# Hybrid three-mixer decoder block on eight cores: four gate units moved into the third mixer's section, its first items loaded and split before the barrier, and the diagonal-block stores issued by ScalarE

## The chip, the cores and the metric

One Trainium2 chip, eight cores. Every core runs the same program on its own inputs: core c computes the 128 output rows number c, and for that works through all rows before them (left-padded with zeros to 1024). The cores don't talk to each other. The metric is the device time of the slowest core, in microseconds.

## The reference, cut to what matters

A decoder block on x (1024 tokens, 1024 channels), float32. Only the part that the change touches is shown in full; the feed-forward layer at the end is plain SwiGLU.

```python
h = rmsnorm(x, norm_mix) * (1.0 + sc_mix) + sh_mix          # sc, sh, gt from silu(c) @ ada_w + ada_b
proj = h @ w_in                                              # q, k, v, gates of three mixers, side by side
y_gla = gla_mixer(...)                                       # o * silu(r)
y_ml  = mlstm_mixer(...)                                     # h * sigmoid(o_raw)
y_gdn = gdn_mixer(qkv, z, a, b, ...)                         # the third mixer, 8 heads of 128

# in gdn_mixer, per head and chunk:
qkv = silu(causal_depthwise_conv(qkv_raw, conv_w))
t_mat = I + tril(beta * k k^T * gamma, -1)
u = triangular_solve(t_mat, v * beta); w = triangular_solve(t_mat, k * beta * exp(cum))
# recurrence over chunks: v_new = u - w S;  o = q_dec S + a_qk v_new;  S = S * decay + k_end^T v_new
return rmsnorm(o, norm_gain) * silu(z)

gates = sigmoid(merge)                                       # one gate per mixer and channel
y = gates[0] * y_gla + gates[1] * y_ml + gates[2] * y_gdn
x = x + gt_mix * (y @ w_out)
x = x + gt_ffn * swiglu(rmsnorm(x, norm_ffn) * (1 + sc_ffn) + sh_ffn)
return rmsnorm(x, norm_final)
```

## The kernel before

The program has three sections with a barrier of all engines between them. Section 1 holds the prologue, the GLA and the mLSTM mixer; section 2 the third mixer (gated DeltaNet) and the gates of the first two; section 3 the output projection and the feed-forward layer. At a barrier all semaphores of the section are cleared (`end_section`). Within a section each engine runs through one list of operations in order, and each takes its own part of an operation (`pe_part`, `act_part`, ... in section 1; `d_pe`, `d_act`, `d_dve`, `d_pool` in section 2). On ScalarE, VectorE and GpSimd (POOL) every step waits for its own end before the next is issued (class `Steps`). SP (SyncE) goes through the same list and issues the DMAs; it waits only for what a load or store needs.

Section 1's list is `plan`. Its tail (line 332 on) holds the last mLSTM heads and between them eight units of the third mixer's gates: for each of four blocks of 256 columns a unit `gate_r` (the z columns) and one `gate_m` (the merge columns). A unit is one load of 1 MB into a RAW slot and sixteen matmul instructions on TensorE (L407); ScalarE and VectorE make gain * z * sigmoid(z) * sigmoid(merge) of the two and keep it in `factor_d`, 1024 columns, used by the heads of section 2 at the very end of each (`d_up`, last chunk). The tail's list is: own1 of head 2, z0, own2 and own0 of heads 2 and 3, m0, ..., z1, own1 of head 3, m1, own2 of head 3, z2, m2, z3, m3.

Section 2's list is `d_plan`. A planner (`interleave`) makes it out of strands: projections, convolutions, the system of each head, the recurrence of each head, the gate jobs, and the modulation. It sets out one operation after the other by the earliest start that fixed costs and weights give, and the result is a fixed list, the same for all engines. The operations that matter here:

- `d_split(i)`: item i (a 128-column block of q, k or v weights, 512 KB, in a ring of four slots) is copied by ScalarE to dw_hi (L1567), and POOL subtracts to dw_lo (L1826). Item i + 2 uses the same dw slot as item i. `d_proj` multiplies (L1435); two PSUM banks take turns, and ScalarE's `d_evac` (L1596, L1593) frees them.
- `g_part`, `g_exp`, `g_fin`: a gate job of 256 columns is four ring loads of 128 columns and 64 matmul instructions (L1447), then ScalarE and VectorE. There are eight jobs (`JOBS`): r and merge of the first mixer, o and merge of the second, four blocks each. Every job is planned with the same pieces and costs.
- `d_blk(h)`: SP stores the 16 x 16 diagonal blocks of the head's matrix to DRAM with eight DMAs (L1907) once VectorE has made the matrix (semaphore kk_read); POOL loads them back with a block per partition (L1835), inverts them in thirty small steps and stores the result (L1849). `d_inv(h)`: SP loads it into xmt (L1914) and VectorE transposes (L1712); the triangular products on TensorE follow (L1513 first), then the head's recurrence: `d_ks`, `d_vn` (ScalarE's v_new, L1655), `d_up`, eight chunks.
- `d_mod`: VectorE accumulates the modulation rows from SP's loads.

In the list, d_blk of head 0 stands behind g_fin of the second job and ahead of d_evac of head 0's second v half; of head 1 behind d_conv of head 2's q (L1609); of head 2 behind d_split(11); of head 3 behind d_query(3); of heads 4, 5 and 6 behind a d_vn (L1655); of head 7 behind d_query(7) (L1651). On POOL, d_split(17) stands right behind d_blk of head 4; its first use is head 6's projection. d_inv stands on VectorE and SP in list order too. Behind the last d_vn of head 7 stand thirteen g_part entries, g_exp and g_fin, d_sum and the last d_up.

At the start of section 2, SP loads four ring slots, ScalarE loads its function table and splits item 0, POOL follows, and TensorE starts.

Of the kernel before, what the change touches and what calls it, by code (L numbers as in the profile page):

```python
# [19 lines left out]
F32 = mybir.dt.float32  # L20
# [5 lines left out]
P = 128  # L26
# [57 lines left out]
def _build(ctx, nc, x, c_col, ada_w, ada_b, norm_mix, norm_ffn, w_in, gla_w_g2, gla_b_g2, gla_b_col, gla_norm,  # L84
           ml_i_bias, ml_f_bias, ml_norm, conv_cols, gdn_a_log, gdn_dt_bias, gdn_norm, w_out, w_ffn_up, w_ffn_down,
           norm_final, real, out):
    sems, section = {}, [ctx.enter_context(ExitStack())]

    def sem(name):
        if name not in sems:  # L90
            sems[name] = section[0].enter_context(nc.semaphore(name))
        return sems[name]
# [57 lines left out]

    RAW_EARLY, RAW_ALL = 3, 6
    RAW = [sb(f"raw{i}", [P, KT, UW]) for i in range(RAW_EARLY)]
    slot1 = here()
# [177 lines left out]

    zm = [unit_op(*o) for o in gates(2, *range(GLA_H))]
    between = [[ml[2][2], ml[3][0]], [ml[2][3], ml[3][1]], [ml[3][2]], [ml[3][3]]]
    tail = [ml[2][1]]
    for n in range(2 * GLA_H):
        tail.append(zm[n])
        tail += between[n] if n < len(between) else []
# [502 lines left out]
    def stream_sp(sp):  # L840
        for u in range(3, len(unit_src)):
            load_unit(sp, u)

    def prologue_pe(pe):
# [232 lines left out]
    with nc.Block() as block:  # L1077
        @block.sync
        def _(sp):
            prologue_sp(sp)  # L1080
            stream_sp(sp)

        @block.gpsimd
        def _(pool):
            step = Steps(pool, "pool_step", sem)
            constants(pool, step)
            for op, a in plan:
                pool_part(pool, step, op, a)

        @block.tensor  # L1090
        def _(pe):
            prologue_pe(pe)
            for op, a in plan[WITHIN:]:
                pe_part(pe, op, a)

        @block.scalar
        def _(act):
            step = Steps(act, "act_step", sem)
            prologue_act(act, step)
            for op, a in plan[WITHIN:]:  # L1100
                act_part(act, step, op, a)

        @block.vector
        def _(dve):
            step = Steps(dve, "dve_step", sem)
            prologue_dve(dve, step)
            for op, a in plan[WITHIN:]:
                dve_part(dve, step, op, a)
# [4 lines left out]
    area["at"] = section0  # L1113
    SLOTS, RING = 2, 4
    LV = len(LEVELS)

    KR, ER = 4, 3
    dw = [[sb(f"dw{i}_{h}", [P, KT, P], F32R) for h in ("hi", "lo")] for i in range(SLOTS)]
    ring = [sb(f"ring{i}", [P, KT, P]) for i in range(3)]
    WIN = P + GDN_TAPS  # L1120
# [82 lines left out]
    G_PIECE = 4  # L1203
    JOBS = [(kind, j) for kind in range(2) for j in range(4)]

    def gate_column(g, q):
        kind, j = JOBS[g]
        base = (COL["gla_r"], COL["ml_o"])[kind] if q < 2 else COL["merge"] + kind * D
        return base + j * UW + q % 2 * P
# [62 lines left out]
    def recurrence(h):  # L1272
        for c in range(NT):
# [4 lines left out]
            else:  # L1278
                if h == GDN_H - 1:
                    yield "d_sum", dict(), [(DVE_, 1.1)], [("d_up", h - 1), ("g_fin", len(JOBS) - 1)]  # L1280
                yield "d_up", dict(h=h, c=c), [(PE_, 0.6), (ACT_, 1.2), (DVE_, 0.8)], [("d_up", h - 1)]

# [276 lines left out]
    def d_act(act, step, op, a):  # L1559
# [68 lines left out]
        elif op == "d_weights":  # L1628
            act.wait_ge(sem("d_w"), 2 * h + 2)
            for c in range(NT):  # L1630
                step(A(a_t[:, h % 2, c], a_t[:, h % 2, c], ACT.Exp, bias=gc[:, h % KR, 0, c:c + 1]),
                     "d_we" if c == NT - 1 else None)
        elif op == "d_keys":
            if h >= ER:
# [30 lines left out]
    def d_dve(dve, step, op, a):  # L1665
# [92 lines left out]
        elif op == "g_exp":  # L1758
# [3 lines left out]
            dve.wait_ge(sem("g_exp"), g + 1)  # L1762
            if kind == 0:
                step.turn(dve.tensor_copy(g_num[:], banks[t % 2][:, 0:UW]), t)
            else:
                step.turn(dve.memset(g_num[:, 0:1], 0.0), t)
# [3 lines left out]
        elif op == "g_fin":  # L1770
# [4 lines left out]
            step(tt(g_exp[:, 0:UW], g_exp[:, 0:UW], g_exp[:, UW:], ALU.add), "g_sum")  # L1775
            if kind == 0:
                step(tt(y_sum[:, cols], y_sum[:, cols], g_num[:], ALU.mult))
# [110 lines left out]
    with nc.Block() as block:  # L1888
        @block.sync
        def _(sp):  # L1890
            for e in range(RING):
                load_ring(sp, e)
            for i in range(MOD_SLOTS):
                load_mod(sp, i)
            for op, a in d_plan:

                if op == "d_split" or (op == "g_part" and a["k0"] == 0):
                    e = RAW_OF[("item", a["i"]) if op == "d_split" else ("gate", a["g"], a["q"])]
                    if RING <= e + RING - 1 < len(RAW_OF):
                        ring_free(sp, e - 1)  # L1900
                        load_ring(sp, e + RING - 1)
                elif op == "d_blk":
                    h = a["h"]
                    sp.wait_ge(sem("kk_read"), 2 * h + 2)
                    for n in range(N_BLK):
                        rows = slice(n * INV, n * INV + INV)
                        sp.dma_start(blk_dram[0, h % 2, :, n].rearrange("c s t -> s c t"), a_t[rows, h % 2, :, rows]) \  # L1907
                            .then_inc(sem("blk_out"), 16)
                elif op == "d_inv":
# [22 lines left out]
        def _(pool):  # L1932
            step = Steps(pool, "pool_step2", sem)
            step(pool.memset(conv_in[:, 0:GDN_TAPS - 1], 0.0), "pad")
            step(pool.memset(pm[:], 0.0), "pm_zero")
            for op, a in d_plan:
                d_pool(pool, step, op, a)
# [7 lines left out]
        def _(act):  # L1945
            step = Steps(act, "act_step2", sem)
            nc.scalar.preload_act_table_set("natural_log_exp_and_others")
            for op, a in d_plan:
                d_act(act, step, op, a)
# [340 lines left out]
```

## Time and profile before

| | us |
|---|---|
| two timed runs | 1125.58 and 1162.38 (median 1143.98) |
| profiled execution | 1111.52 |
| its span on the slowest core (7) | 1109.8 |
| spans of the eight cores | 1096.5 to 1109.8 |
| TensorE busy on core 7 | 988.8 (89%) |
| section 2, first matmul to last gate matmul | 433.27 to 953.64 |

A time in the profile counts from the first instruction of the core. Busy time of TensorE also counts matmuls at the lower granted clock, so a stretch can be full and still slow; the granted clock is given beside it. A wait is put down to the engine that released it last.

### The profile page before, as it was taken

The page shows a single profiled execution, that of the slowest core. Times are in us where ns is not written, and L with a number is a line of the kernel's source. Part 1 is how long each engine was busy: PE and PEld are TensorE (multiplying, and loading weights), DVE is VectorE, ACT ScalarE, POOL GpSimd, SP SyncE. Part 2 cuts the span into 40 slices and gives each one's busy share as a digit, 9 for nine tenths or more (in the row PEclk, how much of TensorE's full clock was granted, in tenths as well). Part 3 has the DMA queues.
Part 4 walks back from the last instruction along what each step waited for, and adds up shares of the span by engine and source line. Part 5 has one row for each costly group of instructions (what it writes and reads, how often), then busy time and mean ns, then how long its engine had stood idle before and what let it go on. Part 6 is the DMA issues. An engine that isn't in the chain of part 4 may idle for free. (4 is left out here: it accounts for less than half of the span.)

```text
span 1109.8 us, 16812 instructions; the slowest of 8 cores (1096.5 to 1109.8 us)
## 1 busy us (share of the span) xinstructions
PE 988.8 (89%) x6385; PEld 849.8 (77%) x6385; DVE 514.7 (46%) x872; ACT 446.4 (40%) x857; POOL 281.3 (25%) x374
## 2 busy tenths in 40 slices
PE   6878999999999984999799899999998868789996
PEld 2356898998999973787777789788887757568885
DVE  0382434327523151444467766666767343233333
ACT  2243524424433221454455665747665211122223
POOL 1001222324224002115251633615344000002222
PEclk9888999999999997988899999989999678899999
DMA  8941003040140535552423323223222794799970
GB/s 267 272 147 39 1 17 99 1 115 1 59 132 1 163 104 152 152 143 62 121 56 89 91 65 93 65 69 81 75 56 73 213 289 125 218 311 307 298 243 19
DMA packets 155076, 135.46 MB, mean 122 GB/s; under 512 B 27490, under 2 KB 136546, under 8 KB 154739
## 3 DMA queue, kind: packets, MB, share of 16 engines
q1 hardware_dynamic: 154484, 133.34, 41.6%
q0 software_dynamic: 512, 1.05, 0.4%
q8 instruction: 51, 0.84, 0.3%
q14 instruction: 29, 0.24, 0.1%
HBM read 130.70 MB, written 3.67 MB: 121 GB/s over the span
## 5 line engine op out<-in xcount | busy, mean ns | idle before, releaser
L1435 PE MATMUL bank<-hT_hi,dw_hi 128*128 128x512 f32 (+1 forms) x320 | 131.4, 411 | 28.6 <-POOL dw_lo L1826 16.0
L1435 PE MATMUL bank<-hT_hi,dw_lo 128*128 128x512 f32 (+1 forms) x320 | 122.3, 382 | 0.0
L1435 PE MATMUL bank<-hT_lo,dw_hi 128*128 128x512 f32 (+1 forms) x320 | 121.9, 381 | 0.0
L786 POOL TENSOR_TENSOR ht_lo<-h_rows,ht_hi 128x1024 fp32r<-128x1024 f32 x28 | 71.1, 2538 | 167.0 <-ACT ht_hi L567 167.0
L1826 POOL TENSOR_TENSOR dw_lo<-ring,dw_hi 128x1024 fp32r<-128x1024 f32 x24 | 59.3, 2470 | 194.5 <-ACT dw_hi L1567 194.4
L2051 PE MATMUL bank<-t_raw,aT 128*128 128x256 f32 x416 | 95.0, 383 | 0.0
L1435 PEld LDWEIGHTS bank<-hT_hi,dw_hi 128*128 128x128 f32 x320 | 63.6, 199 | 38.6 <-POOL dw_lo L1826 16.8
L2051 PEld LDWEIGHTS bank<-t_raw,aT 128*128 128x128 f32 x416 | 79.3, 193 | 13.0 <-issue 2.5
L2212 POOL TENSOR_TENSOR tw_lo<-t_raw,tw_hi 128x1024 fp32r<-128x1024 f32 x11 | 27.2, 2476 | 210.3 <-ACT tw_hi L2120 210.3
L401 PE MATMUL bank<-w_hi,hT_hi 128*128 128x256 f32 x256 | 75.1, 293 | 0.0
L407 PE MATMUL bank<-raw,own_t 128*128 128x256 f32 x320 | 73.7, 385 | 1.3 <-DVE o_ml L776 1.3
L401 PE MATMUL bank<-w_lo,hT_hi 128*128 128x256 f32 x256 | 72.4, 283 | 0.0
L401 PE MATMUL bank<-w_hi,hT_lo 128*128 128x256 f32 x256 | 72.4, 283 | 0.0
L1435 PEld LDWEIGHTS bank<-hT_hi,dw_lo 128*128 128x128 f32 x320 | 63.1, 197 | 11.7
L1435 PEld LDWEIGHTS bank<-hT_lo,dw_hi 128*128 128x128 f32 x320 | 63.9, 200 | 7.7
L407 PEld LDWEIGHTS bank<-raw,own_t 128*128 128x128 f32 x320 | 61.2, 194 | 10.2 <-issue 1.6
L472 PE MATMUL bank<-kw_hi,ht_hi 128*128 128x256 f32 x224 | 67.1, 300 | 2.1 <-DVE kw_lo L696 2.1
L1447 PE MATMUL bank<-ring,own_t 128*128 128x128 f32 x512 | 67.6, 291 | 1.4 <-DMA ring<-w_in 1.4
L1447 PEld LDWEIGHTS bank<-ring,own_t 128*128 128x128 f32 x512 | 65.8, 208 | 2.2 <-DMA ring<-w_in 2.0
L472 PE MATMUL bank<-kw_lo,ht_hi 128*128 128x256 f32 x224 | 64.1, 286 | 0.0
L472 PE MATMUL bank<-kw_hi,ht_lo 128*128 128x256 f32 x224 | 64.0, 286 | 0.0
L401 PEld LDWEIGHTS bank<-w_hi,hT_hi 128*128 128x128 f32 x256 | 49.0, 191 | 5.3 <-issue 4.6
(373 smaller groups left out, 2088.3 us busy)
## 6 DMA issues: line engine op xcount, KB each, us to landing
ring<-w_in SPq DMA_DIRECT2D x56, 512.0 KB, 5.2
raw<-w_in SPq DMA_DIRECT2D x24, 1024.0 KB, 7.7
t_raw<-w_ffn_up SPq DMA_DIRECT2D x22, 1024.0 KB, 12.8
mod_raw<-ada_w SPq DMA_DIRECT2D x64, 256.0 KB, 3.2
t_raw<-w_ffn_down SPq DMA_DIRECT2D x11, 1024.0 KB, 11.7
ada_raw<-ada_w SPq DMA_DIRECT2D x8, 1024.0 KB, 17.9
t_raw<-w_out SPq DMA_DIRECT2D x4, 1024.0 KB, 7.5
h_rows<-x SPq DMA_DIRECT2D x7, 512.0 KB, 14.7
```

What stands on the lines that cost most here:

```text
L401: mm = nc.tensor.matmul(bank, hT[hp][:, k, tile * P:tile * P + P], W[wp][:, k], start=(k == 0 and n == 0), stop=(k == KT - 1 and n == 2))
L407: mm = nc.tensor.matmul(bank, own_t[:, k], RAW[raw_slot[u]][:, k], start=(k == 0), stop=(k == KT - 1))
L472: last = mm(banks[4 + d // 2][:, d % 2 * UW:d % 2 * UW + UW], ht[m % 2][hp][:, d * P:d * P + P], kw[m % 2][wp][:], start=(s == 0 and d % 2 ...
L786: step(pool.tensor_tensor(ht[m % 2][1][:], h_rows[:, OWN - 1 - a["s"]], ht[m % 2][0][:].bitcast(F32), ALU.subtract), "ht_lo")
L1435: last = mm(banks[turn_of(n) % 2][:, 0:w], dw[i % SLOTS][wp][:, k], hT[hp][:, k, c0:c0 + w], start=(k == 0 and p == 0), stop=(k == KT - 1 ...
L1447: last = mm(banks[t % 2][:, q * P:q * P + P], own_t[:, k], ring[e % RING][:, k], start=(k == 0), stop=(k == KT - 1))
L1826: step(pool.tensor_tensor(dw[i % SLOTS][1][:], raw[:], dw[i % SLOTS][0][:].bitcast(F32), ALU.subtract), "dw_lo")
L2051: last = nc.tensor.matmul(banks[n % 2][:, 0:UW], aT[:, k], t_raw_of(u)[:, k], start=(k == 0), stop=(k == KT - 1))
L2212: step(pool.tensor_tensor(w[1][:, 0:4], raw[:, 0:4], w[0][:, 0:4].bitcast(F32), ALU.subtract), "t_lo_pool")
```

## The change

Three things. First, the tail of section 1 keeps four of its eight gate units (blocks 0 and 1); blocks 2 and 3 become two more gate jobs of section 2, of a kind 2, at the head of `JOBS`: there VectorE multiplies z by the gain in place of a copy, and writes `factor_d` in place of y_sum; the last d_up of heads 4 to 7 is planned behind them. Second, the first three ring slots and the two dw slots get addresses that lie in section 1's RAW slots 0 to 2 and the first half of W's high part; SP loads the first three items behind the last unit of section 1, ScalarE copies item 0 to dw_hi ahead of the tail's last own2, POOL makes its dw_lo, and six semaphores outlive the barrier. Section 2 starts with item 0 split, loads only the fourth slot, and ScalarE does not load its table again. Third, the eight stores of d_blk and the wait for kk_read move from SP's list to the same place in ScalarE's. The planner's costs and weights stay.

```diff
+    kept = {name: ctx.enter_context(nc.semaphore(name)) for name in ("ring_in0", "ring_in1", "ring_in2", "ring_in3",
+                                                                      "dw_hi", "dw_lo")}
...
+    dw = [[sb(f"dw{i}_{h}", [P, KT, P], F32R, at=section0 + (2 * i + n) * 4096) for n, h in enumerate(("hi", "lo"))]
+          for i in range(SLOTS)]
+    ring = [sb(f"ring{i}", [P, KT, P], at=section0 + SLOTS * 8192 + i * 4096) for i in range(3)]
...
-    zm = [unit_op(*o) for o in gates(2, *range(GLA_H))]
+    zm = [unit_op(*o) for o in gates(2, 0, 1)]
...
     def stream_sp(sp):
         for u in range(3, len(unit_src)):
             load_unit(sp, u)
+        unit_done(sp, last_in_slot(2))
+        keys_done = max(a["use"] for op, a in plan if op == "key")
+        bank_ready(sp, keys_done)
+        for e in range(3):
+            sp.dma_start(ring[e][:], w_v[:, :, FIRST_COLS[e]:FIRST_COLS[e] + P]).then_inc(sem(f"ring_in{e}"), 16)
...
+    def first_item_act(act, step):
+
+        unit_done(act, last_in_slot(0))
+        act.wait_ge(sem("ring_in0"), 16)
+        step(A(dw[0][0][:], ring[0][:], ACT.Copy), "dw_hi")
+
+    def first_item_pool(pool, step):
+        pool.wait_ge(sem("dw_hi"), 1)
+        step(pool.tensor_tensor(dw[0][1][:], ring[0][:], dw[0][0][:].bitcast(F32), ALU.subtract), "dw_lo")
...
             for op, a in plan:
                 pool_part(pool, step, op, a)
+            first_item_pool(pool, step)
...
             for op, a in plan[WITHIN:]:
+                if (op, a) == plan[-1]:
+                    first_item_act(act, step)
                 act_part(act, step, op, a)
...
-    JOBS = [(kind, j) for kind in range(2) for j in range(4)]
+    JOBS = [(2, 2), (2, 3)] + [(kind, j) for kind in range(2) for j in range(4)]
...
-        base = (COL["gla_r"], COL["ml_o"])[kind] if q < 2 else COL["merge"] + kind * D
+        base = (COL["gla_r"], COL["ml_o"], COL["gdn_z"])[kind] if q < 2 else COL["merge"] + kind * D
...
-                yield "d_up", dict(h=h, c=c), [(PE_, 0.6), (ACT_, 1.2), (DVE_, 0.8)], [("d_up", h - 1)]
+                factor = [("g_fin", JOBS.index((2, h // 2)))] if (2, h // 2) in JOBS else []
+                yield "d_up", dict(h=h, c=c), [(PE_, 0.6), (ACT_, 1.2), (DVE_, 0.8)], [("d_up", h - 1)] + factor
...
+        elif op == "d_blk":
+            act.wait_ge(sem("kk_read"), 2 * h + 2)
+            for n in range(N_BLK):
+                rows = slice(n * INV, n * INV + INV)
+                act.dma_start(blk_dram[0, h % 2, :, n].rearrange("c s t -> s c t"), a_t[rows, h % 2, :, rows]) \
+                    .then_inc(sem("blk_out"), 16)
...
-            if kind == 0:
+            if kind == 2:
+                step.turn(tt(g_num[:], banks[t % 2][:, 0:UW], gain_d[:], ALU.mult), t)
+            elif kind == 0:
...
+            if kind == 2:
+                dve.wait_ge(sem("g_sig"), g + 1)
+                step(tt(factor_d[:, cols], g_num[:], g_exp[:, 0:UW], ALU.mult), "g_done")
+            elif kind == 0:
...
-            for e in range(RING):
-                load_ring(sp, e)
+            load_ring(sp, 3)
...
-                elif op == "d_blk":
-                    h = a["h"]
-                    sp.wait_ge(sem("kk_read"), 2 * h + 2)
-                    for n in range(N_BLK):
-                        rows = slice(n * INV, n * INV + INV)
-                        sp.dma_start(blk_dram[0, h % 2, :, n].rearrange("c s t -> s c t"), a_t[rows, h % 2, :, rows]) \
-                            .then_inc(sem("blk_out"), 16)
...
-            for op, a in d_plan:
+            step.counts["dw_lo"] = 1
+            for op, a in d_plan[1:]:
                 d_pool(pool, step, op, a)
...
-            nc.scalar.preload_act_table_set("natural_log_exp_and_others")
-            for op, a in d_plan:
+            step.counts["dw_hi"] = 1
+            for op, a in d_plan[1:]:
                 d_act(act, step, op, a)
```

## Rows read from the trace of the kernel before

**Rows 1.** Windows of the profiled core: stretch and its length, busy us (instructions) by engine, clock, DMA.

```profile
433.00:560.00 127.00, 112.18 (x682) 99.03 (x682) 55.34 (x85) 57.47 (x100) 35.31 (x48) 0.89 0.48 125
560.00:850.00 290.00, 274.24 (x2185) 238.06 (x2185) 197.40 (x349) 174.92 (x342) 117.08 (x234) 0.99 0.27 73
850.00:960.00 110.00, 80.39 (x592) 73.51 (x591) 42.41 (x90) 25.53 (x63) 9.80 (x22) 0.81 0.69 202
```

**Rows 2.** Timeline, end of section 1: start us, us, engine, line, operation, tiles.

```profile
361.18 31.56 SPq L838 DMA_DIRECT2D raw<-w_in  x7
...
407.19 0.48 DVE L776 SCALAR_TENSOR_TENSOR o_ml<-bank,rs,gain_g 128x256 f32<-128x256 f32 x1
...
407.82 10.60 PE L407 MATMUL bank<-raw,own_t 128*128 128x256 f32 x48 [1.26 <-DVE o_ml L776]
...
421.25 0.42 DVE L715 TENSOR_TENSOR factor_d<-factor_d,e_r 128x256 f32<-128x256 f32 x1
```

**Rows 3.** Timeline, the seam between sections 1 and 2; in brackets idle before and releaser.

```profile
422.99 1.28 ACT L1947 ACT_TABLE_LOAD   x1 [4.09 <-PEq L104]
...
429.67 1.06 ACT L1567 ACTIVATE dw_hi<-ring 128x1024 fp32r<-128x1024 f32 x1 [5.40 <-DMA ring<-w_in]
430.87 4.78 POOL L1826 TENSOR_TENSOR dw_lo<-ring,dw_hi 128x1024 fp32r<-128x1024 f32 x2 [6.77 <-ACT dw_hi L1567]
...
433.27 0.80 PE L1435 MATMUL bank<-hT_hi,dw_hi 128*128 128x512 f32 x1 [14.84 <-POOL dw_lo L1826]
```

**Rows 4.** Windows of line L1447 alone (the gate matmuls): the first of fifteen empty stretches.

```profile
540.00:560.00 20.00, 0.00 (x0) 0.00 (x0) 0.83 0.46 109
```

**Rows 5.** Timeline of TensorE behind the last v_new of head 7.

```profile
939.66 8.44 PE L1447 MATMUL bank<-ring,own_t 128*128 128x128 f32 x72
949.38 2.05 PE L1447 MATMUL bank<-ring,own_t 128*128 128x128 f32 x16 [1.27 <-DMA ring<-w_in]
```

**Rows 6.** Timeline of SP: the eight stores of head 5.

```profile
756.57 3.73 SPq L1907 DMA_DIRECT2D blocks<-a_t  x8
```

**Rows 7.** Timeline around the inversion of head 5.

```profile
761.95 0.55 POOL L1835 DMA_DIRECT2D blk_a<-blocks  x1 [2.34 <-DMA blocks<-a_t]
...
763.40 0.28 ACT L1655 ACTIVATE v_new<-bank 128x128 f32<-128x128 f32 x1
...
787.72 0.55 PE L1513 MATMUL bank<-xm,a_t 128*128 128x64 f32 x3 [1.03 <-DVE xm L1712]
```

**Rows 8.** Line L1835: POOL's own DMA issue, shortest, median and longest in ns.

```profile
L1835 POOL DMA_DIRECT2D blk_a<-blocks x8: 516/548/662, 513.5 to 844.5; - x8
```

**Rows 9.** Timeline around the inversion of head 1.

```profile
557.82 0.40 ACT L1609 ACTIVATE q_f<-conv_q,conv_w 128x128 f32<-128x128 f32 x1
...
558.60 0.55 POOL L1835 DMA_DIRECT2D blk_a<-blocks  x1 [14.75 <-DMA blocks<-a_t]
...
584.79 1.44 PE L1513 MATMUL bank<-xm,a_t 128*128 128x64 f32 x11 [0.69 <-DVE xm L1712]
```

**Rows 10.** Timeline around the inversion of head 4.

```profile
699.76 0.55 POOL L1835 DMA_DIRECT2D blk_a<-blocks  x1 [0.29 <-POOL xmt L1833]
...
700.75 0.28 ACT L1655 ACTIVATE v_new<-bank 128x128 f32<-128x128 f32 x1
...
719.12 0.50 PE L1435 MATMUL bank<-hT_hi,dw_hi 128*128 128x512 f32 x1
```

**Rows 11.** Timeline around the inversion of head 7.

```profile
844.49 0.52 POOL L1835 DMA_DIRECT2D blk_a<-blocks  x1 [21.47 <-DMA blocks<-a_t]
...
845.36 0.40 ACT L1651 ACTIVATE a_q<-a_q,gc 128x128 f32<-128x128 f32 x1 [0.49 <-DVE a_q L1754]
...
873.30 1.12 PE L1513 MATMUL bank<-xm,a_t 128*128 128x64 f32 x4 [5.20 <-DVE xm L1712]
```

**Rows 12.** Timeline behind the place of head 0's d_blk in ScalarE's list.

```profile
512.98 0.60 ACT L1596 ACTIVATE conv_in<-bank 128x512 f32<-128x512 f32 x1
...
513.72 0.47 PE L1435 MATMUL bank<-hT_hi,dw_hi 128*128 128x512 f32 x1
```

More of the change, by code:

```diff
@@ L87, in _build @@
     sems, section = {}, [ctx.enter_context(ExitStack())]
+    kept = {name: ctx.enter_context(nc.semaphore(name)) for name in ("ring_in0", "ring_in1", "ring_in2", "ring_in3",
+                                                                      "dw_hi", "dw_lo")}
     def sem(name):
+        if name in kept:
+            return kept[name]
         if name not in sems:
@@ L151, in _build @@
     RAW_EARLY, RAW_ALL = 3, 6
+    SLOTS, RING = 2, 4
+    dw = [[sb(f"dw{i}_{h}", [P, KT, P], F32R, at=section0 + (2 * i + n) * 4096) for n, h in enumerate(("hi", "lo"))]
+          for i in range(SLOTS)]
+    ring = [sb(f"ring{i}", [P, KT, P], at=section0 + SLOTS * 8192 + i * 4096) for i in range(3)]
     RAW = [sb(f"raw{i}", [P, KT, UW]) for i in range(RAW_EARLY)]
@@ L330, in _build @@
     past_done = max(n for n, (op, a) in enumerate(plan) if op == "outer")
-    zm = [unit_op(*o) for o in gates(2, *range(GLA_H))]
+    zm = [unit_op(*o) for o in gates(2, 0, 1)]
     between = [[ml[2][2], ml[3][0]], [ml[2][3], ml[3][1]], [ml[3][2]], [ml[3][3]]]
     tail = [ml[2][1]]
-    for n in range(2 * GLA_H):
+    for n in range(len(zm)):
         tail.append(zm[n])
@@ L842, in stream_sp, with last_in_slot @@
             load_unit(sp, u)
+        unit_done(sp, last_in_slot(2))
[3 more added lines that the diff above has]
+            sp.dma_start(ring[e][:], w_v[:, :, FIRST_COLS[e]:FIRST_COLS[e] + P]).then_inc(sem(f"ring_in{e}"), 16)
+    FIRST_COLS = [COL["gdn_qkv"] + o * D for o in (1, 0)] + [COL["gdn_qkv"] + D + P]
+    def last_in_slot(c):
+        return max(u for u in raw_slot if raw_slot[u] == c)
+    def first_item_act(act, step):
[5 more added lines that the diff above has]
+        step(pool.tensor_tensor(dw[0][1][:], ring[0][:], dw[0][0][:].bitcast(F32), ALU.subtract), "dw_lo")
     def prologue_pe(pe):
@@ L1113, in _build @@
     area["at"] = section0
-    SLOTS, RING = 2, 4
     LV = len(LEVELS)
     KR, ER = 4, 3
-    dw = [[sb(f"dw{i}_{h}", [P, KT, P], F32R) for h in ("hi", "lo")] for i in range(SLOTS)]
-    ring = [sb(f"ring{i}", [P, KT, P]) for i in range(3)]
+    area["at"] += SLOTS * 8192 + 3 * 4096
     WIN = P + GDN_TAPS
@@ L1775, in d_dve @@
             step(tt(g_exp[:, 0:UW], g_exp[:, 0:UW], g_exp[:, UW:], ALU.add), "g_sum")
-            if kind == 0:
+            if kind == 2:
+                dve.wait_ge(sem("g_sig"), g + 1)
+                step(tt(factor_d[:, cols], g_num[:], g_exp[:, 0:UW], ALU.mult), "g_done")
+            elif kind == 0:
                 step(tt(y_sum[:, cols], y_sum[:, cols], g_num[:], ALU.mult))
@@ L1890, in _ @@
         def _(sp):
-            for e in range(RING):
-                load_ring(sp, e)
+            assert [raw_events[e] for e in range(3)] == [("item", e) for e in range(3)]
+            assert ITEMS[0:3] == FIRST_COLS
+            load_ring(sp, 3)
             for i in range(MOD_SLOTS):
```

## The prediction, made before the changed kernel was run

> **What bounds the kernel now.** I read the cores first: the profiled core 7 is the slowest, so its trace is the time. The chain of waits says little here, since it reaches back only to 960 us, into the feed-forward part, which the change does not touch. So I split the span at its two barriers and asked for the busy time of each stretch [rows 1]. In the third mixer between 560 and 850 us TensorE is busy 274 of 290 us at a granted clock of 0.99: there it is the bound, and any time in which it is made to wait is lost. Around that stretch lie three places where it waits or runs dry. The first is the seam between the sections: the last gate unit's matmuls end at 418.42 us, the last VectorE operation of the section at 421.67 [rows 2], and the next matmul starts at 433.27 after 14.84 us of idle [rows 3]. The second is the start, 433 to 560, with 15 us idle. The third is the end, 850 to 960, with 30 us idle, where the last recurrences run and the remaining gate jobs fill the gaps.
>
> **What the change does, part by part.**
>
> *Four units leave section 1.* They are the last four of the tail: one started before the x48 row, three in it, and after the last matmuls ScalarE and VectorE finish at 421.67. Without them the last work of the section is that of the last mLSTM head, which ends with the VectorE row at 407.19 + 0.48 = 407.67 [rows 2]. That is 14.0 us less.
>
> *The first item is loaded and split before the barrier.* Between 421.67 and the first matmul at 433.27 lie 11.6 us: the barrier (ScalarE starts at 422.99, so 1.3 us), the load of the ring, the copy dw_hi ending at 430.73, and dw_lo on POOL [rows 3]. If ring, dw_hi and dw_lo are there already, only the barrier is left: 10.3 us less. In the tail the new work must hide: the copy (1.06 us on ScalarE) stands before the last head's own2, which it pushes back, but VectorE is then still at the reciprocal of the gate factors; dw_lo on POOL is one half of the 4.78 us that two take, 2.4 us, on an engine with nothing else in the tail. The three ring loads stand on SP behind the last unit's load; SP's seven last loads were all issued by 361.18 + 31.56 = 392.74 us with four units more in the list [rows 2], so the rings arrive some 10 us ahead of need. Cover gone, the load would cost what it does now. Seam and tail together: -24.3 us.
>
> *Two gate jobs more in section 2.* They head the list JOBS, but all jobs have the same pieces and the same costs in the planner, so it lays out the same list with other labels until the eighth job is used up; the two come on top at the end. In the trace three jobs ran by 540 us and five after 840, with no gate matmul in the fifteen 20 us slices between [rows 4]. So the extra work goes to the tail, behind the last head's last v_new. There nothing but gate work is left for TensorE: 72 matmul instructions take 8.44 us, 117 ns each, and the next stall is on a ring load [rows 5]. Two jobs are 128 instructions: 15.0 us at 117 ns; from 939.66 to 951.43 88 took 11.77 us, stall included, 134 ns each, which makes 17.1. I take 16.0 and keep 15.0 to 17.1. The moved units are thus paid back almost whole; without the seam this part is worth nothing.
>
> *The stores on ScalarE.* No row shows a DMA issued by ScalarE. On SP the eight stores of head 5 take 3.73 us from 756.57 [rows 6], and POOL, which waits for them, goes on at 761.95, 1.65 us after the last [rows 7]. Bounds for the price on ScalarE: nothing, or POOL's 0.55 us for one, 4.4 us for eight [rows 8]. I take SP's 3.73, because it is the same kind of instruction with the same shapes. It doesn't lie beside other work: ScalarE waits for each of its operations before the next, so its list stands still while it issues.
>
> Worse is the place. SP went ahead of the others and issued the stores early; ScalarE comes to d_blk only in list order. So the stores land at (end of the operation before d_blk) + 3.73 + 1.65, and POOL's inversion starts then, if that is later than now. Head 1: ScalarE is done with the operation before at 558.22, so 563.60 in place of 558.60: 5.0 us late [rows 9]. TensorE waits for this head's inverse with no slack (0.69 us idle at 584.79): 5.0 us of stall. Head 4: 701.03 + 5.38 = 706.41 against 699.76, 6.7 us late; POOL's next split, queued behind the inversion, is what TensorE takes up at 719.12 without a pause [rows 10]: 6.7. Head 5: 763.68 + 5.38 = 769.06 against 761.95: 7.1 late, TensorE idle 1.03 us at this wait already [rows 7]: 7.1. Head 7: 845.76 + 5.38 = 851.14 against 844.49: 6.7, TensorE idle 5.20 us there already [rows 11]: 6.7. Head 0 is hit otherwise: the evacuation of a projection bank at 512.98 stands right behind d_blk and ends 0.14 us before TensorE needs the bank at 513.72 [rows 12]; 3.73 us later is 3.6 us of stall. The other three heads, by the same subtraction, give 0, 1.8 and 1.9, as TensorE has slack there. Sum: 5.0 + 6.7 + 7.1 + 6.7 + 3.6 + 3.7 = 32.8 us. Behind the waiting engines stand: on ScalarE the next evacuations and v_new, on POOL the next split, on VectorE everything behind d_inv. I take off 5 us for what is absorbed (TensorE has 15.8 us of idle in the stretch [rows 1], and waits just behind a longer stall will find their answer there; bounds 0 and 14). With the issue free, the same subtraction leaves 10.5 us (1.3, 2.9, 3.4 and 2.9 at heads 1, 4, 5 and 7); at POOL's price it gives some 38.
>
> The profile shows this for the queue as such: the stores' own way through the DMA engines (1.65 us behind the issue) is short, and what differs is who issues when. The Trainium skill says the same in "Trainium Kernel Development and Optimization", Key Constraints: DMAs of all queues run on the same 16 engines, and issuing from several "only saves the sequencer's issue time". By that rule the gain of this part is at most SP's 3.73 us a head, and SP is not what anything waits for at most heads. No row shows a queue of ScalarE beside SP's.
>
> *Nothing:* the dropped table load (1.28 us at 422.99 [rows 3]) lies in the seam, counted above. The kept semaphores and the moved addresses add no instruction.
>
> **Sum.** -14.0 - 10.3 + 16.0 + 32.8 - 5 = +19.5 us on the profiled execution's 1111.5 us (span 1109.8): 1131 us. The two runs shown are 1125.58 and 1162.38, their median 2.9% above the profiled one; my sum is on the scale of the profiled execution, and is 1.8% of it.
>
> **Rivals.**
>
> *A, the issue is nearly free for ScalarE.* Then the delay is only that of the place: -24.3 + 16.0 + 10.5 = +2: 1114 us. For it: no row prices it. Against it: SP's 3.73 us for eight. [...]
>
> *B, the stores come sooner.* POOL waited for stores 38.6 us in all: 21.47 at head 7, 14.75 at head 1, 2.34 at head 5 [rows 7, 9, 11]. If ScalarE got to d_blk before SP does now, TensorE's 0.69, 1.03 and 5.20 us would go: -8.3 - 6.9, about 1096 us, with a margin down to 1085. It decides once ScalarE is some 6 us earlier at d_blk than in this trace. Against it: ScalarE's rows stand after POOL's start in heads 4, 5 and 7 or right at it.
>
> *C, clearly slower: the clock falls after each stall.* The stretch 433 to 560, with TensorE's long stalls, has a granted clock of 0.89, and 560 to 850 one of 0.99 [rows 1]. The missing 0.11 of 127 us is 14 us of matmul time lost to the lower level (1.2 for 2.4 GHz), if spread over five or six waits 2 to 3 us each, an estimate. My stalls are of that size and five of them are new in the saturated stretch and behind it: 10 to 15 us more, 1143 us. It decides when a stall of 5 us in that stretch lets the clock fall; the 0.69 and 1.03 us ones did not.
>
> **How the numbers follow.** Forecast, 1115 to 1145: 0.58. A, 1105 to 1116: 0.17. B: 0.10. C, 1140 to 1155: 0.15. About 2% (22 us) is what a measurement of this kernel can tell from no change. Slower by over 2% (above 1134): all of C and 0.25 of the forecast: 0.40. Faster by over 2% (below 1089): half of B, 0.05. The rest, 0.55, within. Range: from between A and B, 1099, to the upper part of C, 1152. Its bounds are those of the issue (10 to 38 us) and of the two jobs (15.0 to 17.1).
>
> **What would show it.** The seam: first matmul of section 2 near 409 us, with some 6 us of idle before it in place of 14.84. The tail: 128 gate instructions more behind the last v_new than now, and seven jobs after the projections in place of five. The stores: ScalarE's DMA rows right behind the operations named, eight of 0.43 us; POOL's waits for stores before blk_a in nearly every head, longer in sum than 38.6 us; TensorE idle at the first triangular product of heads 1, 5 and 7 of some 5 to 12 us. I am wrong if ScalarE's issues are far below 0.4 us, if the gate jobs fill more of the early gaps, or if ScalarE reaches d_blk ahead of this trace.

## The result, and the profile after

The changed kernel takes 1167.53 us (median of 11 runs, 1157.19 to 1243.49) beside 1124.91 us of the kernel before in the same comparison (10 runs): ratio 1.0449, 95% interval 1.0379 to 1.0519. It is slower. The forecast was 1131 us with a range up to 1152, so the time lies outside the range. The profiled execution takes 1162.0 us, span 1160.3 (before: 1111.5 and 1109.8), 50.5 us more.

In single executions pairs of cores show a lower granted clock even in stages that no edit touches (one core of e1 below takes 180.5 us behind the gates, where 156 are usual), so each ratio leaves out the executions that this made clearly longer, and beside it I give the *stretch* from the first matmul of section 2 to the last v_new.

The 50.5 us split cleanly at three instants of TensorE:

| profiled core | before | after | difference |
|---|---|---|---|
| first matmul of section 2 | 433.27 | 410.50 | -22.8 |
| the stretch, to the last v_new | 506.60 | 562.10 | +55.5 |
| gate matmuls behind it | 13.8 | 30.8 | +17.0 |
| from there to the end | 156.2 | 156.9 | +0.7 |

**The seam.** Timeline of the changed kernel, end of section 1 (in brackets idle before, and releaser):

```profile
403.15 1.06 ACT L866 ACTIVATE dw_hi<-ring 128x1024 fp32r<-128x1024 f32 x1
...
404.34 2.34 POOL L870 TENSOR_TENSOR dw_lo<-ring,dw_hi 128x1024 fp32r<-128x1024 f32 x1 [42.78 <-ACT dw_hi L866]
405.47 1.49 DVE L723 TENSOR_TENSOR factor_d<-factor_d,e_r 128x256 f32<-128x256 f32 x1
...
408.67 0.48 DVE L784 SCALAR_TENSOR_TENSOR o_ml<-bank,rs,gain_g 128x256 f32<-128x256 f32 x1
...
410.50 0.77 PE L1465 MATMUL bank<-hT_hi,dw_hi 128*128 128x512 f32 x1 [6.99 <-PEq L108]
```

The section's last VectorE operation ends at 409.15 (421.67 in [rows 2]). The copy and the split lie in front of it, and TensorE is released by the barrier (PEq), no longer by dw_lo as in [rows 3].

**The tail.** Timeline of TensorE in the changed kernel behind the last v_new:

```profile
972.40 8.20 PE L1477 MATMUL bank<-ring,own_t 128*128 128x128 f32 x72
980.85 3.98 PE L1477 MATMUL bank<-ring,own_t 128*128 128x128 f32 x32 [0.25 <-DMA ring<-w_in]
...
999.45 3.95 PE L1477 MATMUL bank<-ring,own_t 128*128 128x128 f32 x32 [0.90 <-DMA ring<-w_in]
```

Up to 1003.40 these are 232 instructions, where the kernel before has 104 from the first line of [rows 5] on. The 128 more are those of the two moved jobs, 17.0 us.

**The stretch.** Windows of TensorE alone, columns as in [rows 1] without the other engines: first the kernel before, core 7, then the changed one, core 4.

```profile
433.27:939.87 506.60, 454.02 (x3350) 0.93 0.40 108
```

```profile
410.50:972.60 562.10, 479.35 (x3350) 0.87 0.36 98
```

The same 3350 instructions keep TensorE busy 25.3 us longer, at a granted clock of 0.87 for 0.93, and it stands idle 82.75 us for 52.58, 30.2 more. So the loss has two halves: matmuls that run slower, and waits. For the waits, the changed kernel's issue line, who waits for it, and the way of its DMAs (the source view of the store's line; ns shortest/median/longest, then us):

```profile
L1667 ACTq DMA_DIRECT2D blocks<-a_t x64: 309/452/1753, 490.0 to 873.3; - x64
...
  POOL blk_a L1876: 89.6, 8
...
DMA to landing us min/median/max: 1.4/1.9/4.4
```

POOL waits 89.6 us for stores, at every head, where three waits of 38.6 us were found before. TensorE's new waits, from its timeline in the changed kernel:

```profile
494.54 0.47 PE L1465 MATMUL bank<-hT_hi,dw_hi 128*128 128x512 f32 x1 [3.69 <-ACT conv_in L1626]
...
574.96 3.68 PE L1543 MATMUL bank<-xm,a_t 128*128 128x64 f32 x16 [8.74 <-DVE xm L1748]
...
579.39 0.63 PE L1465 MATMUL bank<-hT_lo,dw_hi 128*128 128x512 f32 x1
...
712.16 1.06 PE L1524 MATMUL bank<-ident,v_f 128*128 128x128 f32 x8 [2.15 <-DVE a_q L1793]
...
729.36 0.80 PE L1465 MATMUL bank<-hT_hi,dw_hi 128*128 128x512 f32 x1 [3.85 <-POOL dw_lo L1867]
...
783.36 0.79 PE L1581 MATMUL bank<-v_new,k_end 128*128 128x128 f32 x2 [4.22 <-ACT v_new L1691]
...
904.76 0.47 PE L1543 MATMUL bank<-xm,a_t 128*128 128x64 f32 x1 [11.31 <-DVE xm L1748]
```

And the sums over the run (the waits of TensorE; us in total, times, longest), first before, then in the changed kernel:

```profile
PE bank L1551 <- ACT v_new L1655: 7.7, 13, 2.2
...
PE bank L1513 <- DVE xm L1712: 6.9, 3, 5.2
```

```profile
PE bank L1543 <- DVE xm L1748: 21.8, 3, 11.3
PE bank L1581 <- ACT v_new L1691: 14.0, 13, 4.2
```

The rises are 14.9 for xm, 6.3 for v_new, 3.7 at head 0's evacuation, 3.9 at head 4's dw_lo and 2.2 ahead of it (VectorE's a_q there waits for ScalarE): 31 us, about the idle time that came. The waits for v_new are ScalarE's own standstill. Their longest, in head 5, has this ahead of it in the timeline of the changed kernel:

```profile
774.68 4.31 ACTq L1667 DMA_DIRECT2D blocks<-a_t  x8
...
779.03 1.28 ACT L1641 ACT_TABLE_LOAD   x1 [4.38 <-issue]
...
783.03 0.28 ACT L1691 ACTIVATE v_new<-bank 128x128 f32<-128x128 f32 x1
```

The recurrence needs a copy of 0.28 us from ScalarE, but eight issues, a table load, two activations (left out of the lines) and another table load stand ahead of it in the list; TensorE's 4.22 us at 783.36 follow.

### The profile page after: what moved, and what is told of

It is laid out like the page before. It is cut to its first block and busy times, and to the rows that moved or that the text cites. A ratio compares the mean times of both kernels' runs of the same rounds, so it can differ in the third digit from the quotient of the medians.

```text
span 1160.3 us, 16946 instructions; the slowest of 8 cores (1148.3 to 1160.3 us)
## 1 busy us (share of the span) xinstructions
PE 1015.3 (88%) x6449; PEld 876.2 (76%) x6449; DVE 507.4 (44%) x868; ACT 446.6 (38%) x858; POOL 276.6 (24%) x374
## 5 line engine op out<-in xcount | busy, mean ns | idle before, releaser
L1465 PE MATMUL bank<-hT_hi,dw_hi 128*128 128x512 f32 (+1 forms) x320 | 136.8, 428 | 28.7 <-DVE g_num L1802 7.3
L1465 PE MATMUL bank<-hT_lo,dw_hi 128*128 128x512 f32 (+1 forms) x320 | 126.9, 397 | 0.0
L1465 PE MATMUL bank<-hT_hi,dw_lo 128*128 128x512 f32 (+1 forms) x320 | 126.8, 396 | 0.0
L1465 PEld LDWEIGHTS bank<-hT_hi,dw_hi 128*128 128x128 f32 x320 | 67.4, 211 | 39.3 <-issue 25.1
L1477 PE MATMUL bank<-ring,own_t 128*128 128x128 f32 x640 | 84.4, 291 | 2.9 <-DMA ring<-w_in 2.9
L1477 PEld LDWEIGHTS bank<-ring,own_t 128*128 128x128 f32 x640 | 81.4, 207 | 4.5 <-DMA ring<-w_in 2.8
L1465 PEld LDWEIGHTS bank<-hT_hi,dw_lo 128*128 128x128 f32 x320 | 66.8, 209 | 12.5
L1465 PEld LDWEIGHTS bank<-hT_lo,dw_hi 128*128 128x128 f32 x320 | 67.3, 210 | 8.0
L415 PE MATMUL bank<-raw,own_t 128*128 128x256 f32 x256 | 59.7, 387 | 0.0
L415 PEld LDWEIGHTS bank<-raw,own_t 128*128 128x128 f32 x256 | 49.4, 196 | 6.9
```

The source lines that it names most:

```text
L415: mm = nc.tensor.matmul(bank, own_t[:, k], RAW[raw_slot[u]][:, k], start=(k == 0), stop=(k == KT - 1))
L1465: last = mm(banks[turn_of(n) % 2][:, 0:w], dw[i % SLOTS][wp][:, k], hT[hp][:, k, c0:c0 + w], start=(k == 0 and p == 0), stop=(k == KT - 1 ...
L1477: last = mm(banks[t % 2][:, q * P:q * P + P], own_t[:, k], ring[e % RING][:, k], start=(k == 0), stop=(k == KT - 1))
```

## The experiments

The theory after the first trace: the stores on ScalarE make the whole loss, half by late inversions and standstill, half by a lower clock behind the new waits. The rivals are: the moved jobs or the early item disturb the stretch; only the place, or only the issue, counts; the lower clock has nothing to do with the waits.

The table has each run's ratio to the kernel before with its interval (a dash where the comparison gave none), and the stretch with TensorE's busy and idle time in it, mean over those four cores of the profiled run that have the highest granted clock in the stretch.

| run | ratio | stretch | busy | idle |
|---|---|---|---|---|
| before | 1 | 500.1 | 449.8 | 50.3 |
| changed | 1.0449 (1.0379 to 1.0519) | 555.7 | 470.1 | 85.5 |
| e1_stores_sp | 1.0247 (1.0135 to 1.0359) | 507.3 | 455.8 | 51.5 |
| e1_repeat, the same kernel | 1.0085 (0.9999 to 1.0171) | 503.4 | 451.5 | 51.9 |
| e2_stores_act | 1.0476 (1.0359 to 1.0592) | 551.8 | 470.7 | 81.0 |
| e3_behind_keys | 1.0252 (1.0109 to 1.0395) | 532.9 | 463.7 | 69.2 |
| e4_early_item | - | 500.0 | 449.7 | 50.3 |
| e4_repeat, the same kernel | 1.0028 (0.9952 to 1.0104) | 502.5 | 450.7 | 51.9 |
| e5_issue_only | 1.0471 (1.0109 to 1.0834) | 532.9 | 466.9 | 66.0 |
| e6_place_only | - | 509.0 | 451.6 | 57.4 |
| e7_filled | 1.0515 (1.0167 to 1.0863) | 546.0 | 483.4 | 62.6 |
| e8_sp_sooner | 0.9992 (0.9881 to 1.0103) | 496.7 | 448.2 | 48.5 |
| e9_filled_elsewhere | - | 564.5 | 485.3 | 79.2 |
| e10_late_sp | 1.0342 (1.0088 to 1.0595) | 550.5 | 464.8 | 85.6 |

**Do the stores alone make the loss?** The changed kernel with them on SP:

```diff
-        elif op == "d_blk":
-            act.wait_ge(sem("kk_read"), 2 * h + 2)
...
-                act.dma_start(blk_dram[0, h % 2, :, n].rearrange("c s t -> s c t"), a_t[rows, h % 2, :, rows]) \
-                    .then_inc(sem("blk_out"), 16)
...
+                elif op == "d_blk":
+                    h = a["h"]
+                    sp.wait_ge(sem("kk_read"), 2 * h + 2)
...
+                        sp.dma_start(blk_dram[0, h % 2, :, n].rearrange("c s t -> s c t"), a_t[rows, h % 2, :, rows]) \
+                            .then_inc(sem("blk_out"), 16)
```

> The changed kernel with the eight stores a head and their wait put back on SP's list. Theory (the stores on ScalarE cost some 55 us: late inversions, ScalarE's issue time and a lowered granted clock behind each stall): early item and moved units stay, -22.8 us at the seam and tail of section 1 and +17.0 us behind the last v_new as measured in the changed kernel, so about -6 us: ratio to the kernel before 0.99 to 1.00. In its trace POOL waits for stores some 40 us, TensorE idle for xm some 7 us, granted clock between 20 us behind the seam and the last head near that of before. Rival (the two more gate jobs or the early ring loads have disturbed the stretch between): ratio stays above 1.03.

> The changed kernel with only the stores put back on SP, once more in more rounds, as its first comparison left 1.01 to 1.04 although the stretch from the first matmul of section 2 to the last v_new took as long as before. Theory (nothing but the stores makes the change slow): ratio 0.985 to 1.005, the stretch 500 to 508 us on the cores whose clock is undisturbed. Rival (the two more gate jobs or the early item cost something besides): 1.015 or above.

The first ratio, 1.0247, is outside what the theory said. The repeat gives 1.0085, still a little above what I expected, with the value 1 inside the interval. So the 6 us or so that the other two parts should win are not shown. The stretch is within 3.3 us of the one before (503.4 for 500.1). Windows of core 4 of the repeat:

```profile
421.20:927.10 505.90, 454.59 (x3350) 0.93 0.40 109
```

The opposite edit, the kernel before with the stores alone moved to ScalarE (the same lines the other way round):

> The kernel before with one edit: the stores and their wait on ScalarE's list in place of SP's. Theory: +55 us, ratio about 1.05; busy time of TensorE from the first matmul of section 2 to the last v_new up by some 25 us at the same number of instructions, idle time up by some 30. Rival (stores harmless alone; the loss needs the other parts): ratio under 1.01.

Ratio 1.0476 and a stretch of 551.8 us, 51.7 above before. Adding the stores brings the loss and taking them away removes it; the jobs and the early item without the stores lengthen the stretch by no more than these 3.3 us.

**Place or issue?** Three kernels with half of it each. First, ScalarE still issues, but right behind the evacuations of d_keys of the same head, where the masked products are just done (and one semaphore for even and one for odd heads, as a store can now go out before POOL has waited for the head ahead):

```diff
                            scale=gex[:, h % KR, 1, c:c + 1]), "k_end" if c % 4 == 3 else None)
+            act.wait_ge(sem("kk_read"), 2 * h + 2)
+            for n in range(N_BLK):
...
+                    .then_inc(sem(side("blk_out", h)), 16)
```

> The changed kernel with the stores still issued by ScalarE, but standing in its list right behind the evacuations of d_keys of the same head (14 to 30 places earlier) instead of at d_blk. One semaphore for even and one for odd heads. Theory 'place': the loss comes mostly from where the stores stand, so POOL waits for stores less than before (under 40 us) and the ratio falls to about 1.00; what ScalarE's 8 x 3.7 us of issue time still costs is what is left above 0.995. Rival 'issue': each 4 us of standstill of ScalarE stalls TensorE wherever it stands, ratio 1.03 or more.

POOL waits 36.0 us for stores on core 0, as with SP, so nothing is late. The ratio, 1.0252, falls between the two theories: the stretch is still 29.5 us longer than with SP, with TensorE's waits on v_new in place of those on xm (core 0):

```profile
PE bank L1581 <- ACT v_new L1690: 16.4, 15, 3.1
```

Second, the stores on SP, and on ScalarE eight DMAs of the same shape that nobody waits for:

```diff
+        elif op == "d_blk":
+            act.wait_ge(sem("kk_read"), 2 * h + 2)
...
+                act.dma_start(spare_dram[h, :, n].rearrange("c s t -> s c t"),
+                              ident[rows].rearrange("s (c t) -> s c t", c=NT)).then_inc(sem("spare_out"), 16)
```

> The changed kernel with the real stores back on SP, and in place of them on ScalarE's list at d_blk eight DMAs of the same shape from a constant tile into a DRAM tensor that nobody reads: ScalarE pays for the issue, nobody waits for what it issues. Theory (place and issue each make about half of the loss, as the run with the stores behind d_keys suggests): from the first matmul of section 2 to the last v_new some 525 to 535 us, against 503 to 507 with the stores on SP and 554 to 562 in the changed kernel; TensorE's idle there some 15 us above the 50 with the stores on SP; POOL waits for stores some 40 us as before. Rival (the issue is free for ScalarE and all of the loss is lateness): 503 to 510 us. Rival (all of it is the issue): 550 or more.

The theory's 525 to 535 held: 532.9 us. Windows of core 0, and TensorE's waits there:

```profile
421.50:950.20 528.70, 462.22 (x3350) 0.91 0.40 105
```

```profile
PE bank L1582 <- ACT v_new L1692: 17.8, 14, 3.6
...
PE bank L1544 <- DVE xm L1749: 4.7, 1, 4.7
```

So the standstill of ScalarE costs about 29 us by itself at both places in the list that were tried, although no store is late. Third, the place alone: POOL's inversion waits for ScalarE's coming to d_blk, where ScalarE does one copy of a column.

```diff
+        elif op == "d_blk":
+            step(A(o_sq[:, 0:1], eps[:], ACT.Copy), "act_there")
...
+            pool.wait_ge(sem("act_there"), h + 1)
             pool.wait_ge(sem("blk_out"), 16 * N_BLK * (h + 1))
```

> The changed kernel with the stores back on SP, but POOL starts each head's inversion only when ScalarE has come to d_blk in its list and done one copy of a single column there (some 0.2 us): the lateness of the place without the issue time and without the stores' own way. Theory: from the first matmul of section 2 to the last v_new some 515 to 530 us against 503 to 507 with the stores on SP; TensorE's idle for xm of heads 1, 5 and 7 some 10 us above that run, and its busy time in the stretch above 452 us at the same number of instructions. Rival (lateness is hidden, all of the loss is ScalarE's standstill): 503 to 510 us.

I expected 515 to 530 and got 509.0, inside the rival's 503 to 510: 5.6 us more than with SP. Windows of core 4:

```profile
407.40:916.80 509.40, 451.14 (x3351) 0.93 0.40 108
```

Standstill 29.5 and place 5.6 leave some 17 of the 52.3 us between the changed kernel and the one with the stores on SP. What neither run had is that the stores themselves start late, so that their issue and their way come behind the late place. With SP issuing, but only after ScalarE's mark:

```diff
                 elif op == "d_blk":
                     h = a["h"]
                     sp.wait_ge(sem("kk_read"), 2 * h + 2)
+                    sp.wait_ge(sem("act_there"), h + 1)
                     for n in range(N_BLK):
```

> The changed kernel with the stores issued by SP, but only once ScalarE has come to d_blk in its list and done one copy of a single column: as late as in the changed kernel (place, 3.7 us of issue and the stores' own way), with ScalarE itself free. Lateness of the place alone has cost some 8 us, ScalarE's standstill alone some 28, both and the stores' own way some 54. Theory (what is missing, some 18 us, is the rest of the lateness, the stores' issue and way behind the late place): from the first matmul of section 2 to the last v_new 520 to 535 us on undisturbed cores, against 503 to 507 with the stores on SP, TensorE's idle for xm of heads 1, 5 and 7 near the changed kernel's 9, 3 and 10 us. Rival (lateness and standstill make each other worse, so that neither alone shows it): 505 to 517 us.

It came out at 550.5 us, above both. TensorE's waits on core 5, and POOL's:

```profile
PE bank L1543 <- DVE xm L1744: 31.7, 5, 11.0
```

```profile
POOL blk_a L1872 <- DMA blocks<-a_t: 81.8, 8, 25.4
```

The stores' issue and way, some 5 us more of lateness at each head, came with 41.5 us more than the place alone (28.2 of idle time, 13.2 of busy time). One reservation: SP itself stands 81 us at the mark in this run, and what is queued behind it (ring loads, the way back of the inverses) is held up too. How much of the 41.5 us is the stores' lateness and how much this hold-up was not separated. Lateness (47.1) and standstill (29.5) do not add up to the 52.3 us that both cost in the changed kernel; that a wait for the one hides the other is my reading, not shown.

**Does the lower clock come from the waits?** 84 matmuls that nobody reads (two instructions each in the trace) are put where the changed kernel stands idle:

```diff
             b = LEVELS[v]
+            for _ in range({1: 36, 5: 8, 7: 40}.get(h, 0) if v == 0 else 0):
+                mm(SYS_BANK[h % 2][:, 0:P], ident[:], ident[:], start=True, stop=True)
             pe.wait_ge(sem(side("d_x", h)), (LV + 1) * (h // 2) + v + 1)
```

> The changed kernel with 84 more matmuls of two constant tiles (0.22 us each at full clock) that nobody reads: 36, 8 and 40 of them ahead of TensorE's wait for xm in heads 1, 5 and 7, where it stands idle 9, 3 and 10 us; some 19 us of work more. Theory (each stall is followed by some 6 us at half the clock): the granted clock behind these three stalls stays at 1.0, and from the first matmul of section 2 to the last v_new it takes 4 to 10 us less than the changed kernel's 554 to 562, although TensorE does more. Rival (the low clock does not come from the stalls): the stretch takes as long as before or longer, and the clock in the 10 us behind head 1's wait stays near 0.55.

Windows of 10 us at head 1's wait and behind it (length, busy, clock), first the changed kernel, then the filled one:

```profile
565.00:575.00 10.00, 1.26 (x7) 0.78 0.18 39
575.00:585.00 10.00, 9.97 (x58) 0.71 0.09 26
585.00:595.00 10.00, 9.11 (x120) 0.80 0.40 107
595.00:605.00 10.00, 10.00 (x52) 0.68 0.29 80
```

```profile
563.00:573.00 10.00, 9.88 (x81) 1.00 0.17 39
573.00:583.00 10.00, 9.28 (x97) 1.00 0.10 28
583.00:593.00 10.00, 9.62 (x118) 1.00 0.52 139
593.00:603.00 10.00, 8.37 (x42) 1.00 0.34 80
```

Timeline of the filled kernel at the same place:

```profile
564.69 8.20 PE L1535 MATMUL bank<-ident 128*128 128x128 f32 x72
573.25 2.00 PE L1545 MATMUL bank<-xm,a_t 128*128 128x64 f32 x16 [0.37 <-DVE xm L1750]
...
575.83 0.40 PE L1465 MATMUL bank<-hT_hi,dw_lo 128*128 128x512 f32 x1
```

The 8.74 us of idle are 0.37 now, and the projection's matmul behind it takes 0.40 us where the changed kernel had 0.63 at 579.39. The stretch is 9.7 us shorter than the changed kernel's with some 19 us of work more. The ratio can't show this (1.0515, interval 1.0167 to 1.0863).

How much of the slower matmuls is this? Without its 19.2 us of unread matmuls the filled kernel keeps TensorE busy 464.2 us: 5.9 less than the changed kernel, and 12.7 more than with the stores on SP. The three waits thus stand for some 6 of the 20 us (10 of 22 with all eight cores of the kernel before and of the changed one, 451.8 and 474.0). Behind a wait that was not filled, the 4.22 us for v_new at 783.36, the changed kernel's clock is low too (0.66). The kernel before has 1.00 around the same step of head 5 [rows 7]; its row, the second one, has the busy times of all five engines:

```profile
780.00:790.00 10.00, 6.64 (x23) 0.66 0.03 7
```

```profile
760.00:780.00 20.00, 18.86 (x106) 15.99 (x105) 11.18 (x26) 13.43 (x25) 13.03 (x35) 1.00 0.20 57
```

The control to the filled run has the same matmuls in heads 3, 4 and 6, where the changed kernel does not wait for xm:

```diff
-            for _ in range({1: 36, 5: 8, 7: 40}.get(h, 0) if v == 0 else 0):
+            for _ in range({3: 36, 4: 8, 6: 40}.get(h, 0) if v == 0 else 0):
```

> Control to the run with filled stalls: the same 84 matmuls, but ahead of TensorE's wait for xm in heads 3, 4 and 6, where the changed kernel does not stand idle. Theory (in the first run they were free because they lay in stalls, and gained because they kept the clock): here they cost their own 19 us or a little less, so the stretch from the first matmul of section 2 to the last v_new takes 568 to 582 us. Rival (matmuls more cost nothing here anyway): 554 to 562 us.

It took 564.5 us, 8.8 above the changed kernel on the four cores (570.5 as a mean over all eight), which lies between the theory's 568 to 582 and the rival's 554 to 562. That is less than their own 19 us, but 18.5 more than in the stalls. It is one execution, whose cores lie between 557 and 582 us. The matmuls weren't free here, and it was their place that made them pay.

**A version that beats both?** The early item alone was put on the kernel before (eight gate units stay in section 1, stores on SP; the diff is against the changed kernel, without its lines for the stores, which are those shown above):

```diff
-    zm = [unit_op(*o) for o in gates(2, 0, 1)]
+    zm = [unit_op(*o) for o in gates(2, *range(GLA_H))]
...
-    JOBS = [(2, 2), (2, 3)] + [(kind, j) for kind in range(2) for j in range(4)]
+    JOBS = [(kind, j) for kind in range(2) for j in range(4)]
```

> The kernel before with only the early item: the first three ring loads and the split of the first item ahead of the barrier; all eight gate units of the third mixer stay in section 1, stores on SP. Theory: the 10.3 us of the seam, or somewhat less where the loads are not hidden: ratio 0.991 to 1.00. Rival (the ring loads stand behind the last units and come late, or a head start in section 2 is lost at the next wait): ratio 1.00 or above.

> The kernel with only the early item once more, in more rounds, as the candidate that beats both kernels: first matmul of section 2 some 10 us earlier than in the kernel before, all else the same, ratio 0.985 to 0.995. Rival (no gain that can be measured): ratio 0.997 or above.

Idle ahead of the first matmul falls from 14.84 us [rows 3] to 4.62, in the timeline of core 0 of the repeat:

```profile
422.62 0.76 PE L1465 MATMUL bank<-hT_hi,dw_hi 128*128 128x512 f32 x1 [4.62 <-PEq L108]
```

The stretch is as before, so some 10 us should be won; the ratio, 1.0028 (0.9952 to 1.0104), doesn't show it and does not exclude the rival. The same kernel with SP's stores standing at d_keys in SP's list:

```diff
-                elif op == "d_blk":
+                elif op == "d_keys":
```

> The kernel with only the early item, and SP's stores standing in SP's list at d_keys of their head in place of d_blk, so that they go out as soon as the products are masked; one semaphore for even and one for odd heads. Theory (rival B of the prediction: stores that come sooner take away the waits for xm of heads 1, 5 and 7, 0.7 to 5 us each): POOL waits for stores under 30 us, the stretch from the first matmul of section 2 to the last v_new 490 to 500 us on undisturbed cores, ratio 0.975 to 0.99. Rival (SP's ring loads behind a waiting store come late and TensorE waits for dw_lo instead, or POOL's earlier start only moves the wait): 500 us or more, ratio as with the early item alone.

POOL's wait for stores falls to 19.7 us and the stretch to 496.7, both as expected, 3.4 us under before; the ratio, 0.9992 (0.9881 to 1.0103), is above the 0.975 to 0.99 that I expected. No version was shown to be faster than the kernel before.

## Why the prediction was wrong

*Seam and tail of section 1:* -24.3 predicted, -22.8 measured. This step was right. The 1.5 us lie in the end of the last VectorE row, 409.15 for 407.67; VectorE's product at 405.47, ahead of it, takes 1.49 us beside POOL's split, where it took 0.42 [rows 2].

*Two gate jobs more:* +16.0 predicted (15.0 to 17.1), +17.0 measured. This step was right in place and size.

*Price of the issue on ScalarE:* SP's 3.73 us for eight was taken; the rows show 4.31 at head 5 and a median of 452 ns each. This was right, and rival A (nearly free) falls. The Trainium skill says in "DMA: Bandwidth & Descriptors", Issuing engines are not separate DMA queues, that what several issuers save is the sequencer's time, "usually small relative to the DMA itself". For one store here it is about a quarter, 452 ns of a median 1.9 us from issue to landing. The eight of a head follow each other on ScalarE, 3.6 us, and it is this sum that its list waits for.

*Waits of TensorE:* 32.8 - 5 = 27.8 us predicted, 30.2 measured in idle time. The sum came out, but in part by luck. The parts are: head 0 predicted 3.6, measured 3.7; head 4 6.7 and 3.9 + 2.2; head 7 6.7 and 6.1 (11.31 less the 5.20 of before); but head 1 5.0 and 8.1 (8.74 less 0.69), and head 5 7.1 and 0.7 at xm (1.73, the third of the waits that make the 21.8, less 1.03), where TensorE had already waited 4.22 us for v_new at 783.36. For "on ScalarE the next evacuations and v_new", which the text named as queued, only head 0 had a price. The 6.3 us more for v_new, which the sum put at nothing, more than make up for the 3.9 by which the waits for xm fell short (14.9 for 18.8). The standstill alone costs 29 us (e5), a price that the prediction doesn't have.

*The clock: this is the step that failed.* The sum -14.0 - 10.3 + 16.0 + 32.8 - 5 has no term for it. The slower matmuls behind the new stalls stood beside it as rival C, with a chance of 0.15 and 10 to 15 us, and C's 1140 to 1155 is too low as well for the 1162.0 us. Measured were +25.3 us of busy time for the same 3350 instructions (20.3 on the four cores of the table), nearly as much as the waits themselves. With it the sum would have been +19.5 + 25.3 = +44.8 for +50.5 measured. The row that gave it away was [rows 1]: 0.89 in the stretch with long stalls, 0.99 in the saturated one. I put stalls of 5 to 7 us into the saturated stretch and left it at 0.99. The filled run shows the cause at three of the waits, some 6 of the 20 us. That the rest comes about in the same way is not shown by an experiment; it is likely, since e3 and e5, with half of the waits, have 12 and 15 us of it, and e6, with few, none (against the 451.5 of the stores on SP).

The Trainium skill has the rule in "TensorE: Matmul & The Clock Gate", Part 1: "the default state is throttled, and activity releases the throttle". The trace agrees: behind the 8.74 us the share is 0.71, between the levels of 1.2 and 2.4 GHz, and with the wait filled it is 1.00.

*Rival B* (stores sooner) fell for the changed kernel, since ScalarE reached d_blk later than SP in every head (on core 0 10 to 26 us behind the masked products, SP 0.2 to 19). As an edit of its own (e8) its mechanism worked in part: on core 7 one wait for xm of 4.4 us is left where three had 6.9 us in all, and the stretch is 3 to 6 us shorter, hardly more than the 2.5 and 3.9 us by which two executions of one kernel differ in the table.

## What to carry to other kernels

A DMA costs the issuing engine its issue time, and an engine with an ordered list of work for others should not pay it: some 3.6 us eight times on ScalarE, with TensorE waiting for its 0.28 us copies, cost 29 us without any store being late. When a forecast puts stalls of several microseconds into a stretch where TensorE is saturated at full clock, price the slower matmuls behind each stall too; here they cost 0.6 to 0.8 of the stalls again. Slack is a threshold: the late place alone cost 6 us, and with some 5 us of lateness more at each head it was 47 us (with SP held up too).

## What the runs showed that I had not expected

Matmuls that compute nothing made the kernel's stretch 9.7 us shorter when they filled waits. And in one place VectorE nearly stood still while POOL worked on a product of its own: the VectorE row at 405.47 above takes 1.49 us and overlaps POOL's row from 404.34 to 406.68 by 1.2 us; the same operation in the kernel before takes 0.42 [rows 2].
